# Casting the weights of 11 of 32 experts to bf16 in DRAM during the projections, and moving the zero rows of the expert buffer into the attention

**Profiler page.** The page is one execution under the profiler, slowest core; times in us unless marked ns, Lnnn a source line. Parts: engine busy times, 40 slices in busy tenths (PEclk is TensorE's granted clock), DMA queues, the critical chain, the costliest instruction groups (busy, mean ns, idle before and its releaser), DMA issues.

```text
span 1932.0 us, 32085 instructions; the slowest of 8 cores (1905.3 to 1932.0 us)
## 1 busy us (share of the span) xinstructions
PE 1226.1 (63%) x9989; PEld 790.4 (41%) x10108; DVE 875.5 (45%) x1740; ACT 651.2 (34%) x1539; POOL 588.1 (30%) x650
## 2 busy tenths in 40 slices
PE   1679888887677575388840496666667776666300
PEld 1345444444344453155530364444444454444200
DVE  1344555564455599322250653333334333333255
ACT  1455556655488987222210111111111111111032
POOL 2123444442253342112106143333333333332000
PEclk9898999998856998576765698888888888888755
DMA  9643334333263120874504199999999999999498
GB/s 189 124 137 107 113 119 125 122 120 122 72 185 100 51 51 2 151 176 108 132 22 181 44 178 195 194 192 191 190 189 192 190 190 189 190 190 185 120 321 317
DMA packets 143425, 288.25 MB, mean 149 GB/s; under 512 B 33269, under 2 KB 74357, under 8 KB 133020
## 3 DMA queue, kind: packets, MB, share of 16 engines
q0 software_dynamic: 63040, 134.81, 39.9%
q1 hardware_dynamic: 80220, 151.39, 25.9%
HBM read 506.47 MB, written 101.94 MB: 315 GB/s over the span
## 4 chain that ended last, share of the span: by engine, by line
DMA 32%; PE 31%; ACT 12%; issue 11%; DVE 6%; POOL 5%; ACTq 1%; POOLq 1%; SPq 0%; DVEq 0%; another core or an unknown queue 0%
DMA YT<-arena 21%; PE p_pf L439 7%; DMA arena<-YT 4%; PE p_pf L1289 3%; DMA arena<-w_in 2%; PE p_pf L459 2%; PE p_pf L1655 2%; DMA arena<-ewu 2%; ACT arena L1167 2%; PE p_pf L1271 2%; PE p_pf L1273 2%; PE p_pf L1643 2%; ACT arena L520 2%; PE p_pf L477 1%; PE p_pb L1143 1%
## 5 line engine op out<-in xcount | busy, mean ns | idle before, releaser
L1643 PE MATMUL p_pf<-arena 128*128 128x192 bf16 x2048 | 214.3, 272 | 179.4 <-DVE arena L1810 163.8
L1643 PEld LDWEIGHTS p_pf<-arena 128*128 128x128 bf16 x2048 | 195.3, 108 | 197.8 <-issue 186.4
L439 PE MATMUL p_pf<-arena 128*128 128x512 bf16 x976 | 258.6, 412 | 14.0 <-DMA arena<-w_in 9.8
L1731 ACT ACTIVATE arena<-p_pf 128x192 f32<-128x192 f32 x128 | 42.1, 331 | 425.7 <-PE p_pf L1643 230.9
L1558 POOL DMA_INDIRECT arena<-ewg,arena x30 | 31.2, 1040 | 412.7 <-PE p_pf L1694 380.3
L439 PEld LDWEIGHTS p_pf<-arena 128*128 128x128 bf16 x1024 | 99.1, 103 | 123.9 <-issue 36.7
L1167 ACT ACTIVATE arena<-p_pf,arena 128x512 bf16<-128x512 f32 x192 | 128.8, 832 | 14.7 <-PE p_pf L1116 14.3
L1655 PE MATMUL p_pf<-arena 128*128 128x512 bf16 x450 | 115.0, 412 | 7.0 <-issue 4.9
L1817 DVE TENSOR_TENSOR arena<-arena,p_pf 128x512 bf16<-128x512 f32 x30 | 73.0, 2432 | 99.9 <-PE p_pf L1655 99.9
L1776 DVE SCALAR_TENSOR_TENSOR arena<-arena 128x2 f32<-128x2 f32 x32 | 5.3, 165 | 214.4 <-DMA YT<-arena 214.4
L1143 PE MATMUL p_pb<-arena 128*64 128x128 bf16 (+1 forms) x1280 | 62.3, 235 | 44.5 <-POOL arena L1187 22.8
(11 more groups left out here) (250 smaller groups left out, 2707.1 us busy)
## 6 DMA issues: line engine op xcount, KB each, us to landing
arena<-ewg POOLq DMA_DIRECT2D x32, 1024.0 KB
arena<-ewu POOLq DMA_DIRECT2D x32, 1024.0 KB
arena<-ewd POOLq DMA_DIRECT2D x32, 1024.0 KB
arena<-xw SPq DMA_DIRECT2D x48, 512.0 KB, 4.8
XB<-arena SPq DMA_DIRECT2D x78, 258.0 KB, 5.4
arena<-YT SPq DMA_DIRECT2D x16, 1024.0 KB, 14.9
arena<-XB SPq DMA_DIRECT2D x62, 258.0 KB
arena<-XB SPq DMA_DIRECT2D x64, 129.0 KB
```

The lines of the kernel that those rows point to most:

```text
L439: ins = e.matmul(t[:, 0:c1 - c0], lhsT=xnT[i % 2][:, c, :], rhs=win[:, c, c0:c1], start=(c == 0), stop=(c == 7))
L1643: ins = e.matmul(pf[u % 3][:, t * 256:t * 256 + CAP], lhsT=w[:, c, fc * 128:(fc + 1) * 128], rhs=xT[ex % 2][:, c, :], start=(c == 0), stop ...
L1731: e.activation(out=sgb[q % 2][:, 0:CAP], in_=pf[u % 3][:, 0:CAP], func=AF.Silu).then_inc(a_sl, 1)
```

**Timings so far.**

| | us |
|---|---|
| median of 3 runs | 1933.71 (1930.98 to 1940.17) |
| the profiled execution | 1933.84 |
| its span on the slowest core (core 0) | 1932.0 |
| spans of the eight cores | 1905.3 to 1932.0 |

**Task.**

```python
u = rmsnorm(h)
gq, gk, gv, gg, lrf, lrb, aq, ak, av = split(u @ w_in)        # w_in: 1024 x 3104
mixed = concat(bidirectional_gla(gq, gk, gv, gg, lrf, lrb),    # 4 heads, chunked linear attention
               dilated_attention(aq, ak, av))                  # 8 heads, dilations 1, 4, 16
h = h + mixed @ w_out
u = rmsnorm(h)
# router: best of 4 groups, then the best 2 of its 8 experts; 32 experts in all
y = sum over the token's 2 experts of weight * (silu(u @ w_gate[e]) * (u @ w_up[e])) @ w_down[e]
out = rmsnorm(h + y)
```

**Modification.** The weights of experts 3, 6, 8, 11, 13, 16, 18, 21, 23, 26 and 28 are copied, once per execution, from the float32 inputs to bf16 scratch tensors in DRAM: 33 DMAs from DRAM to DRAM on POOL's queue, about one in each step of the projections, ahead of POOL's computation of that step. `load_expert` reads these eleven from the scratch tensors, with no cast. The 78 stores of zero rows go from `sp_A` to the start of `sp_B`, and SP waits for them at the end of that stage. So that `zx` lasts until then, `junkg` gets memory of its own. To free semaphores, the stores of GV and GG share one pair, and those of VS and KS another; a writer then waits for both stores.

```diff
+    PRE = (3, 6, 8, 11, 13, 16, 18, 21, 23, 26, 28)
+    WGS = dscr("WGS", [len(PRE), 128, 4096], BF16)
+    WUS = dscr("WUS", [len(PRE), 128, 4096], BF16)
+    WDS = dscr("WDS", [len(PRE), 512, D], BF16)
...
-        junkg = zxf[:, 0:512].rearrange("p (h c) -> p h c", h=4)
-        assert AR.off <= M0 + 16384
+        AR.off = MC + 512 + 2048
+        junkg0 = sb("junkg", [128, 512])
+        assert AR.off <= M0 - 512
+        junkg = junkg0.rearrange("p (h c) -> p h c", h=4)
...
-        st_gv, st_gg, st_vs, st_qs, st_ks = sem2("st_gv"), sem2("st_gg"), sem2("st_vs"), sem2("st_qs"), sem2("st_ks")
+        st_gvg, st_qs, st_kvs = sem2("st_gvg"), sem2("st_qs"), sem2("st_kvs")
...
                     if n > 1:
-                        e.wait_ge(st_vs[b], 16 * (n // 2))
+                        e.wait_ge(st_kvs[b], 32 * (n // 2))
                         e.wait_ge(d_vone, n - 1)
                     e.tensor_copy(out=vab[b][:, 8, :], in_=vc[:, n:n + 1].broadcast_to([128, 64])).then_inc(d_vone, 1)
...
+        def cast(e, m0, m1):
+            for m in range(m0, m1):
+                k, t = m // 3, m % 3
+                if t < 2:
+                    e.dma_start(out=(WGS, WUS)[t][k], in_=(ewg, ewu)[t][PRE[k]].rearrange("(p c) n -> p (c n)", c=8)).then_inc(c_pre, 16)
+                else:
+                    e.dma_start(out=WDS[k], in_=ewd[PRE[k]]).then_inc(c_pre, 16)
...
         def pool_A(e):
...
             for n in range(NTW + 1):
                 j = n - 1
+                if n < NTW:
+                    cast(e, 3 * len(PRE) * n // NTW, 3 * len(PRE) * (n + 1) // NTW)
...
         def sp_A(e):
-            e.wait_ge(c_zx, 2)
             for n in range(NTW + 1):
...
-                for blk in range(3 * (n - 4), min(3 * (n - 3), NROW // 128)):
-                    if blk >= 0:
-                        e.dma_start(out=XB[blk * 128:(blk + 1) * 128, :], in_=zx).then_inc(c_zero, 16)
...
-            e.wait_ge(c_zero, 16 * (NROW // 128))
...
         def sp_B(e):
+            e.wait_ge(c_zx, 2)
+            for blk in range(NROW // 128):
+                e.dma_start(out=XB[blk * 128:(blk + 1) * 128, :], in_=zx).then_inc(c_zero, 16)
             for u in range(16, 24):
...
+            e.wait_ge(c_zero, 16 * (NROW // 128))
...
             e.dma_start(out=wout, in_=w_out.rearrange("(c p) n -> p c n", p=128)).then_inc(c_wo, 16)
+            e.wait_ge(c_pre, 16 * 3 * len(PRE))
             for ex in range(NBUF - 1):
                 load_expert(e, ex)
...
         def load_expert(e, ex):
             b = ex % NBUF
+            if ex in PRE:
+                k = PRE.index(ex)
+                e.dma_start(out=wgb[b].rearrange("p c n -> p (c n)"), in_=WGS[k]).then_inc(ld_wgu[b], 16)
+                e.dma_start(out=wub[b].rearrange("p c n -> p (c n)"), in_=WUS[k]).then_inc(ld_wgu[b], 16)
+                e.dma_start(out=wdb[b], in_=WDS[k].rearrange("(c p) n -> p c n", p=128)).then_inc(ld_wd[b], 16)
+                return
             e.dma_start(out=wgb[b], in_=ewg[ex].rearrange("(p c) n -> p c n", c=8)).then_inc(ld_wgu[b], 16)
```

More of the change, by code:

```diff
@@ L314, in build_program @@
         c_sp, c_pool, c_win, c_dve, c_zero = sem("c_sp"), sem("c_pool"), sem("c_win"), sem("c_dve"), sem("c_zero")
-        c_zx = sem("c_zx")
+        c_zx, c_pre = sem("c_zx"), sem("c_pre")
         def sp_const(e):
@@ L583, in act_A @@
                         if io > 1:
-                            e.wait_ge(st_gg[b], 16 * (io // 2))
+                            e.wait_ge(st_gvg[b], 32 * (io // 2))
                         e.wait_ge(p_u, U["g", n] + 1)
@@ L665, in dve_A @@
                         if nown(n - 1) > nown(n - 2):
-                            e.wait_ge(st_gv[b], 16 * (nown(n - 2) // 2 + 1))
+                            e.wait_ge(st_gvg[b], 32 * (nown(n - 2) // 2 + 1))
                     e.tensor_copy(out=vbf[b], in_=bank("v", n)[:, :]).then_inc(d_v, 1)
                     if n > 1:
-                        e.wait_ge(st_vs[b], 16 * (n // 2))
+                        e.wait_ge(st_kvs[b], 32 * (n // 2))
                         e.wait_ge(d_vone, n - 1)
@@ L801, in sp_A @@
                         e.wait_ge(d_v, j + 1)
-                        e.dma_start(out=GV[jo * 128:(jo + 1) * 128, :], in_=vbf[b2]).then_inc(st_gv[b2], 16)
+                        e.dma_start(out=GV[jo * 128:(jo + 1) * 128, :], in_=vbf[b2]).then_inc(st_gvg[b2], 16)
                         e.wait_ge(a_g, jo + 1)
-                        e.dma_start(out=GG[jo * 128:(jo + 1) * 128, :], in_=gbf[b2]).then_inc(st_gg[b2], 16)
+                        e.dma_start(out=GG[jo * 128:(jo + 1) * 128, :], in_=gbf[b2]).then_inc(st_gvg[b2], 16)
                     e.wait_ge(a_av, j + 1)
                     e.wait_ge(d_vone, j + 1)
-                    e.dma_start(out=VS[j * 128:(j + 1) * 128, :], in_=vab[b2].rearrange("p h d -> p (h d)")).then_inc(st_vs[b2], 16)
+                    e.dma_start(out=VS[j * 128:(j + 1) * 128, :], in_=vab[b2].rearrange("p h d -> p (h d)")).then_inc(st_kvs[b2], 16)
                     if is_own(j):
@@ L811, in sp_A @@
                     e.wait_ge(d_rope, R0[j + 1])
-                    e.dma_start(out=KS[j * 128:(j + 1) * 128, :], in_=krb[b2]).then_inc(st_ks[b2], 16)
+                    e.dma_start(out=KS[j * 128:(j + 1) * 128, :], in_=krb[b2]).then_inc(st_kvs[b2], 16)
             for b in range(2):
-                e.wait_ge(st_gv[b], 16 * (NTO // 2))
-                e.wait_ge(st_gg[b], 16 * (NTO // 2))
+                e.wait_ge(st_gvg[b], 32 * (NTO // 2))
                 e.wait_ge(st_qs[b], 16 * (NTO // 2))
-                e.wait_ge(st_ks[b], 16 * (NTW // 2))
-                e.wait_ge(st_vs[b], 16 * (NTW // 2))
-            e.wait_ge(c_zero, 16 * (NROW // 128))
+                e.wait_ge(st_kvs[b], 32 * (NTW // 2))
         ld_vg = [sem("ld_vg%d" % i) for i in range(4)]
```

2 lines of the change are left out of this document (1 added, 1 removed).

**Effect.** New time over old: 0.9648, so faster.

The change took 1863.16 us (median of 4 runs, 1854.2 to 1869.79), the kernel before, beside it, 1936.94 (4 runs, 1930.98 to 1951.65): a ratio of 0.9648, 95% interval 0.9614 to 0.9683. The profiled run took 1854.2 us, the shortest of its four; its span is 1852.7 on core 4 and 1850.7 on core 0, the core of the rows of before.

What follows compares the result with a forecast made beforehand. The prediction took the experts' weight transfers to set the pace, with the engines setting it in the projections. 1933.8 - 105 (bf16 loads) + 4 (stores) + 2 (last casts) = 1835 us; own range 1818 to 1858, eight-in-ten range 1815 to 1872.

Steps and rivals of the forecast that it cites:

- The charge by reads: Experts: a casting load is charged by the float32 bytes it reads, 7.69 MB an expert at 323 GB/s.
- The 105: Experts: us saved by eleven experts loading bf16, 10 x 9.74 + 7.8; bounds 0 and 113.
- 216 and 324: Projections: us of transfers for the 33 casts, charged by reads only, or with both sides sharing one limit.
- I take 4, near nothing: Projections: us lost to K stores landing late behind casts; bounds 0 and 62, the latter over 16 halo tiles.
- rival 1: Projections choke: casts and stores share engines, L671 or the normalisation waits; price 30 to 62 us, say 1880; chance 0.16.
- held by two casts, lands after 16.3 us: Projections: upper bound for a delayed K store, 3.9 us late in each of 16 halo tiles, 62 us.
- The argument that VectorE waits for no transfer today: Projections: VectorE's seven kinds of wait name no transfer, used for a store cost near nothing and against rival 1.
- The last two casts, +2: End of projections: casts issued near 510 us share engines with the normalisation's first loads; 0 to 13 us, taken as 2.
- Cost 0; above, 10: Attention: moved zero rows fit SP's 64 us of idle queue, costing 0; 10 if they also slow the loads.
- some 49 us: Attention: how far off step 64, which needs the V loads, still is when the second half of them ends.
- rivals 2 to 4: TensorE becomes the bound, 1870 (0.05); bf16 loads as slow as casts, 1940 (0.04); casts on few engines, 1982 (0.05).

Runs made afterwards that it cites:

- batches 1 and 2: Changed kernel with casts from step 3 of the projections, 1860.52 us; then with one cast a step, four in the attention, zero rows split, 1852.42 us.
- the last run of batch 2: Changed kernel with one cast a step from step 3, the last four in the attention, and zero rows split in three: 1852.42 us, ratio 0.9541.

**Why the prediction was right and wrong.**

**What bounds the kernel, and the gain: right in mechanism, up to 12 us low in size.** Forecast 20.1 us an expert, 225 GB/s, share near 1.0 and about 100 us less at VectorE's wait; measured 19.55, 228, 1.03 and 104 less. The charge by reads holds: at 228 GB/s an expert of 19.55 us writes 4.46 MB; 15 of these 25 are cast on loading and read 3.15 MB more, 1.89 on the mean, and 6.35 MB in 19.55 us are 325 GB/s, as before (323). The Trainium skill (HBM Reference, Specifications (TRN2)) has about 358 GB/s for a core's share; with all cores at work core 0 shows 323 to 325 here, before and after. The 105 became 117 on this core and 104 to 117 on all, so the term was inside its bounds of 0 and 113 on four cores and 1 to 4 us outside on the four others. The run with the casts unused shows that nothing else of the change gives this gain.

**The casts' price: between its bounds.** The 33 casts take 252 us of the transfer engines on core 0 and 220 on core 4, where 216 and 324 were the ends. The share in the projections rose to 0.70 to 0.94, as forecast (0.7 to 0.95).

**The projections: the step "I take 4, near nothing" failed.** Measured +21.8: 15.6 us left of one wait of 20.1, and 6.2 at the end of the stage. It is rival 1's mechanism, a store held up by casts, at VectorE's L671, and rival 1's sign, an end more than 15 us later with VectorE waiting there; but at one tile and not at 16, so with a third of its upper price of 62 and under its lower one of 30. The sum of transfers for the first tiles, 88 to 115 us in 90, had pointed there; what it missed is the order: the first three casts pile up behind `w_in` in POOL's queue and run without a gap just as the first K store goes out. The bound "held by two casts, lands after 16.3 us" was too short, as three casts held it for 32.8. The argument that VectorE waits for no transfer today speaks for the load of today, not for that of the changed kernel. The Trainium skill (DMA: Bandwidth & Descriptors, Queues, rings and completion order) lets each engine change queues only after a whole packet, so a store of many small packets would meet a cast's packet at each turn; the trace is in line with that, with 11 to 33 store records of 1 KB on 16 engines in 5 us, about one for each engine and cast record of 4.6 us. The padded casts, at a quarter of the packet or less, kept the sum of the waits, 18.6 us; so a turn's length isn't all of it.

**The last two casts, +2: too low, and in another place.** The prediction had them delay the normalisation's first loads by 0 to 13 us. They delay the last stores of the projections, for which these loads are held: the 6.2 us above, inside the bounds. With one cast in the last step the delay is gone (2.9 and 2.6 us from store to load in batches 1 and 2, against 2.3 before and 8.1). The normalisation itself is 2.4 us shorter.

**The attention: "Cost 0; above, 10" failed.** Measured +15.8. The mis-sized term is the duration of the 78 stores: 43 us of issue and 64 of transfer were forecast from three at a time and from a rate of 320 GB/s; one after another they took 95.7, at 215 GB/s. So the V loads start 38 us late, and 14.4 of the 15.8 us are TensorE's wait for them. The slack of "some 49 us" (45 in the trace of before) covered the late start, but left 8.6 us for the loads themselves, which took 23. Split in three, the zero rows leave no such wait, and the attention is 9.7 us shorter on one chip. On the odd cores, which don't wait for V, it is still 6 to 9 us longer: there the step that failed is that the zeros' traffic costs nothing, and the run with the zero rows back in the projections has none of this.

**The total.** 1835 was forecast and 1863.16 measured, 28 us above. Against the forecast's terms core 0 has +18 in the projections, -4 in the normalisation, +16 in the attention and -12 in the experts, 18 in all; core 4 ends 2 us later, and the median of the runs lies 9 above the profiled one. The 1863 lies outside the forecast's own range of 1818 to 1858; it lies inside 1815 to 1872 because that took in the near half of rival 1, and because the experts' extra 12 us made up for most of an attention that no rival had. That it lies inside is in part luck. POOL's wait for the casts costs nothing, as forecast; rivals 2 to 4 didn't happen: TensorE isn't the bound, bf16 loads are faster, and the casts use all engines.

**Open.** What the last 5 to 12 us in the attention are with split or paced zero rows (they are gone with the zero rows, and late instruction loads are one reading); why the zero stores run at 215 GB/s on core 0 and 206 to 253 over the cores; why a cast outside the projections costs about what it gains even where the mean share is low; why the same doubled step delays a store on some cores and not on others; and why the experts differ by more between batches than one expert is worth.

**What to carry to other kernels.**

A transfer that is moved into a stage with "room" is paid by whoever waits there for a small transfer, so look at the place and order in which the added ones run (what stands ahead of them in their queue, and which stores go out just then) and not at the mean share. One big copy per pipeline step was nearly free here (a stall of 0 to 9 us by core); two back to back cost 0 to 6.5 us each time, and three behind another bulk load 20 us. The last step counts too: what is still in flight there delays the stores that the stage's end waits for. A bulk of stores ahead of needed loads on one queue delays them by its full transfer time, at the rate it gets in that stage: split it around the loads.

**What the runs showed of the hardware.**

- Copies with a cast from DRAM to DRAM between unbroken blocks run as 32 packets of 32 KB written (65 KB read), 2.4 to 5.8 us a packet; a copy of 2 MiB takes 8.3 to 12.8 us from issue to landing (medians of the eight cores, all at work).
- Issuing isn't free of the transfer: with 78 stores in a row SP's issue took 1.23 us each, against 0.55 where three came at a time.
- 20.6 MB of zero rows went at 215 GB/s on core 0 and 206 to 253 over the cores, where the final sum reaches 319.
- TensorE stood idle for up to 6.5 us with no releaser, ending 1.4 to 2.6 us after a 16 KB transfer on the instruction queue, while casts and zero rows were under way (share 1.08 from 700 to 760 us in the last run of batch 2).
